# Reordering the first transfers, the rows of four modulation pieces and three output stores in a decoder trunk kernel

### Which function is being tuned?

```
mod = silu(c) @ ada_w + ada_b                     # 6 x 1024 columns: sh1 sc1 g1 sh2 sc2 g2
h   = x*(1+sc1) + sh1
z   = h @ w_in                                    # q, k, v, forget, conv B/C/h, pool, gates
att = forgetting attention(q, k, v, logf)         # samples: paged cache of 1024 rows
out = (g0*(att@w_a) + g1*(conv@w_c) + g2*(pool@w_p)) @ w_o
x   = LN1(alpha*x + g1*out)
h2  = x*(1+sc2) + sh2
y   = LN2(alpha*x + g2*((silu(a)*b) @ w_down)),   a, b = h2 @ w_gate_up
```

### What was edited?

The first slab is issued as two halves with a semaphore of their own (`first_in`). The identity is issued by POOL ahead of its memsets, no longer third on ScalarE's queue; the first memset makes the constant of the stand-in products. `WARM_UP` goes from 34 to 36. The rows of pieces 4, 5 and 6 come at steps 42, 78 and 110 of the value product (48, 84 and 114 before). Those of piece 7 leave it (step 140) and come before the query product's second tile, with the transpose before its fourth. ScalarE issues the stores of keys and values, and the loads of `poolw` and `xown`, after it has copied the first half of the convolution's C branch.

```diff
-ADA_IN_V = {48: 4, 84: 5, 114: 6, 140: 7}
+ADA_IN_V = {42: 4, 78: 5, 110: 6}
-WARM_UP = 34
+WARM_UP = 36
@@ sync
+            for i in range(2):
+                sp.dma_start(slab[0][:, 4 * i:4 * i + 4, :], a["ada"][0][:, 4 * i:4 * i + 4, :]).then_inc(s["first_in"], 16)
             for j in range(KD // 2):
-                load_slab(j)
+                if j:
+                    load_slab(j)
                 load_key_weights(2 * j)
@@ gpsimd
             link = Links(pool, s["pool_link"])
+            pool.dma_start(ident, a["cst"][:, C_ID:C_ID + P]).then_inc(s["id_in"], 16)
             G.memset(meanw[:, :], 1.0 / D).then_inc(s["consts"], 1)
@@ scalar
             act.dma_start(vec[:, :], a["vec"]).then_inc(s["vec_in"], 16)
-            act.dma_start(ident, a["cst"][:, C_ID:C_ID + P]).then_inc(s["id_in"], 16)
...
-            act.wait_ge(s["kown_done"], HP + 1)
-            act.dma_start(out["k_own"], kown[:, :, :]).then_inc(s["out_k"], 16)
-            act.wait_ge(s["v_ev"], 3 * KD)
-            act.dma_start(out["v_own"], val[:, KD - 1, :]).then_inc(s["out_v"], 16)
-            act.wait_ge(s["vs_ev"], 3)
-            act.dma_start(out["v_new"], vnew[:, :]).then_inc(s["out_vn"], 16)
             act.dma_start(blk[:, :], a["blk"]).then_inc(s["blk_in"], 16)
-            act.dma_start(poolw[:, :, :], a["poolw"]).then_inc(s["pw_in"], 16)
-            act.dma_start(ax[:, :, :], a["xown"]).then_inc(s["xown_in"], 16)
             act.wait_ge(s["e_pre"], 1)
             link(A.activation(et[:, :, :], et[:, :, :], ACT.Exp))
             A.activation(et[:, :, :], et[:, :, :], ACT.Ln, bias=1.0).then_inc(s["e_done"], 1)
+            modrow_copy(7)
+            def outputs():
+                ...
             for b in range(2):
                 act.wait_ge(s["cc_done"], b + 1)
                 A.copy(cc[:, 2 * b:2 * b + 2, :], pair(2 + 2 * b, CST + N)).then_inc(s["cc_ev"], 1)
+                if b == 0:
+                    outputs()
@@ tensor, slab_rows
-                pe.wait_ge(slab_in[k // 2 % SLAB_BUFS], 16 * (k // 2 // SLAB_BUFS + 1))
+                if k < 2:
+                    pe.wait_ge(s["first_in"], 32)
+                else:
+                    pe.wait_ge(slab_in[k // 2 % SLAB_BUFS], 16 * ((k // 2 + 1) // SLAB_BUFS))
@@ tensor, query product
-            gemm(("wq", 0), ..., before={1: lambda: ada_t(7)})
+            gemm(("wq", 0), ..., before={1: lambda: ada_rows(7), 3: lambda: ada_t(7)})
```

More of the change, by code:

```diff
@@ L292, in modcol @@
             return mod[:, j, i, c:c + 1]
-        names = """c_in vec_in id_in cst_in bf_in xown_in st_in ptab_in blk_in pw_in slab0_in slab1_in  wv0_in wv1_in
+        names = """c_in vec_in id_in cst_in bf_in xown_in st_in ptab_in blk_in pw_in slab0_in slab1_in first_in  wv0_in wv1_in
             wk0_in wk1_in wk2_in wk3_in x0_in x1_in x2_in x3_in x4_in x5_in x6_in x7_in
@@ L575, in _ @@
             A.activation(et[:, :, :], et[:, :, :], ACT.Ln, bias=1.0).then_inc(s["e_done"], 1)
+            modrow_copy(7)
+            def outputs():
+                act.wait_ge(s["kown_done"], HP + 1)
+                act.dma_start(out["k_own"], kown[:, :, :]).then_inc(s["out_k"], 16)
+                act.wait_ge(s["v_ev"], 3 * KD)
+                act.dma_start(out["v_own"], val[:, KD - 1, :]).then_inc(s["out_v"], 16)
+                act.wait_ge(s["vs_ev"], 3)
+                act.dma_start(out["v_new"], vnew[:, :]).then_inc(s["out_vn"], 16)
+                act.dma_start(poolw[:, :, :], a["poolw"]).then_inc(s["pw_in"], 16)
+                act.dma_start(ax[:, :, :], a["xown"]).then_inc(s["xown_in"], 16)
             for b in range(2):
@@ L1189, in _ @@
             own, own_c, own_p = hown[:, :, HALO:], hown[:, :, HALO - CST:], hown[:, :, :]
-            gemm(("wq", 0), 4, own, (0, 1), "q_done", ([v_evicted(12)], [v_evicted(13)]), before={1: lambda: ada_t(7)})
+            gemm(("wq", 0), 4, own, (0, 1), "q_done", ([v_evicted(12)], [v_evicted(13)]), before={1: lambda: ada_rows(7), 3: lambda: ada_t(7)})
             forget_t()
```

### What did one profiled run look like?

One profiled execution on the slowest core, in us unless ns is written; L12 is line 12 of the kernel. 1 busy time (PEld: TensorE's weight loads), 2 busy tenths in 40 slices (PEclk: granted clock), 3 DMA queues, 4 the chain that ended last, 5 costly groups with the idle time before them and its releaser, 6 DMA issues.

```text
span 441.1 us, 8323 instructions; the slowest of 8 cores (434.1 to 441.1 us)
## 1 busy us (share of the span) xinstructions
PE 422.7 (96%) x3627; PEld 392.6 (89%) x3627; DVE 203.1 (46%) x391; ACT 88.5 (20%) x187; POOL 33.9 (8%) x68
## 2 busy tenths in 40 slices
PE   8799999999998999899999999999999999999992
PEld 8576676999988999779997999997999999999992
DVE  0344559899682944684591563317550000000025
ACT  1232248321113330133013320004000000000004
POOL 0000000000002000533330000203000000000000
PEclk9699999999998999999999999999999999999998
DMA  6999971607855977606899999999933999997001
GB/s 214 324 303 304 285 241 46 245 1 263 309 194 178 347 275 279 244 16 238 298 331 317 345 346 333 339 328 345 359 149 117 334 325 327 343 346 309 1 0 52
DMA packets 16421, 109.70 MB, mean 249 GB/s; under 512 B 3736, under 2 KB 6496, under 8 KB 9856
## 3 DMA queue, kind: packets, MB, share of 16 engines
q1 hardware_dynamic: 14352, 102.77, 68.2%
q0 software_dynamic: 976, 4.85, 3.3%
q10 hardware_dynamic: 1056, 1.54, 1.0%
HBM read 107.37 MB, written 1.75 MB: 247 GB/s over the span
## 4 chain that ended last, share of the span: by engine, by line
PE 85%; DVE 6%; DMA 6%; ACT 2%; issue 1%; ACTq 0%; DVEq 0%
PE ps L1183 27%; PE ps L1382 17%; PE ps L1071 10%; PE ps L1394 9%; PE ps L1153 7%; DMA cst<-in_cst 3%; DMA slot<-in_ada 3%; PE ps L1359 2%; PE ps L1235 2%; PE ps L1058 2%; PE ps L1222 1%; DVE slot L765 1%; DVE adasum L765 1%; PE ps L1038 1%; PE ps L1326 1%; PE ps L1079 1%
## 5 line engine op out<-in xcount | busy, mean ns | idle before, releaser
L1183 PE MATMUL ps<-hown,slot 128*128 128x136 f32 (+2 forms) x704 | 85.0, 281 | 0.0
L1183 PEld LDWEIGHTS ps<-hown,slot 128*128 128x128 f32 x704 | 83.9, 190 | 0.5 <-issue 0.4
L1382 PE MATMUL ps<-h,slot 128*128 128x136 f32 x640 | 75.9, 279 | 0.0
L1382 PEld LDWEIGHTS ps<-h,slot 128*128 128x128 f32 x640 | 74.9, 190 | 0.2 <-issue 0.2
L984 DVE TENSOR_TENSOR ff<-ps,sil 128x272 f32<-128x272 f32 x11 | 4.9, 441 | 93.6 <-PE ps L1382 84.9
L1394 PE MATMUL ps<-ff,slot 128*128 128x136 f32 x352 | 42.6, 279 | 0.0
L1394 PEld LDWEIGHTS ps<-ff,slot 128*128 128x128 f32 x352 | 41.6, 190 | 0.0
L1153 PE MATMUL ps<-wvhi,hhi 128*128 128x260 f32 x128 | 36.7, 287 | 0.0
L765 DVE SCALAR_TENSOR_TENSOR slot<-slot,ct 128x512 f32<-128x512 f32 x49 | 36.5, 745 | 0.0
L765 DVE SCALAR_TENSOR_TENSOR adasum<-slot,ct,adasum 128x512 f32<-128x512 f32 x49 | 36.5, 744 | 0.0
L1153 PE MATMUL ps<-wvhi,hlo 128*128 128x260 f32 x128 | 36.3, 283 | 0.0
(11 more groups left out here) (227 smaller groups left out, 534.3 us busy)
## 6 DMA issues: line engine op xcount, KB each, us to landing
slot<-in_gu SPq DMA_DIRECT2D x11, 2048.0 KB, 18.6
slot<-in_ada SPq DMA_DIRECT2D x8, 2048.0 KB, 10.6
slot<-in_g SPq DMA_DIRECT2D x6, 2048.0 KB, 10.3
slot<-in_dn SPq DMA_DIRECT2D x11, 1024.0 KB, 15.8
slab<-in_ada SPq DMA_DIRECT2D x4, 2048.0 KB, 12.9
slot<-in_cv SPq DMA_DIRECT2D x3, 2048.0 KB, 11.5
slot<-in_br SPq DMA_DIRECT2D x3, 2048.0 KB, 15.4
hx<-in_x SPq DMA_DIRECT2D x8, 516.0 KB, 16.7
```

The costliest lines, as they stand in the source:

```text
L1183: m = mm(o, w[:, k, t * P:(t + 1) * P], x[:, k, :], start=k == 0, stop=k == depth - 1)
L1382: m = mm(ps[:, b, (t % 2) * N:(t % 2 + 1) * N], w[:, k, t * P:(t + 1) * P], h2[:, k, :], start=k == 0, stop=k == KD - 1)
```

### How long did it take before?

| | |
|---|---|
| three timed runs | 441.33, 441.53, 442.08 us (median 441.53) |
| profiled execution | 442.94 us; span of the slowest core 441.1 us |
| spans, cores 0 to 7 | 439.2, 435.3, 434.1, 437.6, 435.7, 441.1, 437.1, 438.2 us |
| busy on core 5 | PE 422.7 us (96%), DVE 203.1 (46%), ACT 88.5 (20%), POOL 33.9 (8%) |
| PE share of the chain that ended last | 85%; DVE 6%, DMA 6% |
| granted clock, 15 to 20 us | core 5 0.50; cores 0, 1, 3, 6 0.66; cores 2, 4, 7 1.00 |
| wait of line 1066 for `selc` | cores 0 to 7: 1.9, 2.0, 0.6, 2.7, 1.6, 1.7, 0.6, 2.0 us |
| wait of line 1038 for the sums | cores 0, 3, 4, 5, 6, 7: 1.6, 0.2, 1.2, 2.0, 1.6, 1.6 us; cores 1, 2 none |

### Did it help?

The kernel needs nearly the same time, 0.49% less.

The changed kernel takes 439.6 us in the median of nine runs (437.67 to 440.49), against 441.62 us for the kernel before. The ratio is 0.9951, with a 95% interval of 0.9936 to 0.9966: 2.0 us faster (441.62 - 439.6). The profiled execution took 440.0 us; its slowest core spans 438.2 us (441.1 before).

A forecast was written before the change was run, and what follows sets the result against it. TensorE, 96% busy on the slowest core, bounds the kernel. Terms 1.2 + 1 + 2.0 = 4.2 us on core 5, near 0.5 us on fast cores; the slowest falls some 3.3 us, to 438.2 us, range 435.8 to 441.2.

The forecast's parts named there:

- The rows of piece 7: Late in the value product: taken after the query product's first tile, the rows are ready and TensorE's 1.97 us wait goes.
- The outputs: ScalarE's five issues leave the window of the convolution weights; claimed to be off the path, with no gain counted.
- The rows of pieces 4 to 6: Value product: issued at earlier steps, these rows still have their sums ready 1 us or more ahead; no gain counted.
- The start: Before the first key product: shorter identity wait and full clock, 1.2 us and about 1 us on core 5, almost nothing on core 2.
- 1.2 us for the identity: Start, core 5: the identity on POOL's own queue comes before 14.7 us, cutting TensorE's 1.71 us wait; counted 1.2 us.
- 1 us for the clock: Start, core 5: a smaller gap avoids clock 0.50, where the second stand-in group took 3.76 us; counted about 1 us.
- the floor: Start: the first slice of x limits the gain; core 2 waited for it until 15.10 us.
- the strongest way to a slower kernel: Start: identity some 3 us later, at 17.7 us, holds the first modulation; kernel near 443 us; chance of slower 0.10.

### Why was the prediction right in its direction and too large in its size?

**What the change did.** It made the kernel 2.0 us faster (441.62 to 439.6 us, ratio 0.9951, interval 0.9936 to 0.9966). The main cause is that TensorE's waits for modulation piece 7 are gone, in the middle of the kernel. Between the products for the sample's keys and the first hidden product the cores took 233.8 to 237.4 us before, and 233.9 to 234.0 us after. With the later part of the change alone (the rows of the pieces and the outputs) the kernel took 440.31 us (ratio 0.9959, interval 0.9935 to 0.9984); with the new start alone (first slab in halves, identity on POOL's queue, 36 stand-in products of a constant in place of 34) it took 441.76 us (1.0, 0.9984 to 1.0015). Two waits of TensorE went: the one for VectorE's sums of modulation piece 7 at the end of the value product, 0.2 to 2.0 us on six of eight cores, and one for that piece's modulation before the forget transposes, 0.6 to 1.1 us on three cores.

**The rows of piece 7: right, and worth more than their wait.** The prediction priced the move of these rows into the query product at the wait, 1.97 us on the slowest core. The wait went on every core. On that core the middle fell from 237.4 to 234.0 us, by 3.4 us: 2.0 us of wait, and about 1.4 us with a granted clock that had been 0.95 from 130 to 165 us and is 1.00 now; the row products behind the wait had taken 0.55 us instead of 0.40. With the new start alone, a core that waited 2.1 us at this place again took 237.6 us, with a clock of 0.95 in the same stretch. The lower clock does not follow each such wait: another core of that execution waited 2.0 us, kept 1.00 and took 236.0 us.

**The outputs: wrong.** The prediction called the five issues on ScalarE's queue off the path. On core 0 four of them, with one more that stayed, kept ScalarE from the table load for Exp for 4.57 us, and Exp, Ln and then the modulation of piece 7 are in order behind them. Moving only these issues gave 441.34 us against 441.93 us (ratio 0.9981, interval 0.9962 to 0.9999), and the wait before the forget transposes, 1.1 us on core 0, was gone from all cores. The Trainium skill, "ScalarE: Activation LUTs", section "What ACT_TABLE_LOAD costs", gives about 1283 ns for one table load; the trace agrees, with 1.28 us each for the loads of Exp and of Ln. The two loads (2 x 1.28 us) are on the way to piece 7's modulation, so the issues in front of them delay it; TensorE waited for it on three of the eight cores.

**The rows of pieces 4 to 6: right that they bring nothing by themselves.** The prediction had only said that their sums are ready in time. Issued at the earlier steps alone, with piece 7 left where it was, the kernel took 442.02 us against 442.12 us (ratio 1.0002, interval 0.9982 to 1.0022), and three cores kept a wait for piece 7's sums of up to 1.7 us.

**The start: the failed step.** The prediction counted 1.2 us for the identity and 1 us for the clock on the slowest core, and took 15.10 us, when x's first slice was there on the core that began its key product first, as the floor. The wait and the low clock went as described: in place of the wait for the identity, 0.6 to 2.7 us before, 0.5 us for ScalarE's copy were left on all cores, and the second stand-in group ran at full clock everywhere, 2.03 us instead of 3.76 us on what had been the slowest core. But the slice of x came at 17.1 to 17.3 us on three cores, TensorE stood idle for 2.3 to 2.6 us in place of the waits that had gone, and on those cores the granted clock from 20 to 60 us was 0.96 to 0.97. The slowest core reached the products for the sample's keys at 72.4 us, against 71.9 us before: the 2.2 us of this term measured nothing. What the prediction named as the strongest way to a slower kernel, an identity that lands at 17.7 us from POOL's queue, did not come either: VectorE had made its product of the identity by 13.1 us on every core. The trace of before already had two cores whose first modulation waited for x until 16.7 us; the slow cores, and not the quickest, should have set the floor.

The new start also has a price that the prediction did not count. The stand-in products now begin at 2.3 us, not 1.0, and there are more of them; they end at 12.5 us or later on most cores. On the four cores of the changed kernel that did not wait for x (0, 3, 5 and 6) the sample's keys come 56.1 us after the first product with the slab, which follows the last stand-in without a wait. With the later part alone the quickest core began its slab products at 11.2 us and reached the sample's keys at 67.4 us; with the new start no core of a kernel with all its bytes was there before 68.5 us. The slowest core decides the time and waits for x instead, so this should have cost nothing here; fewer stand-ins were not tried.

That the transfers hold the slow cores, and not something else of theirs, was shown by taking bytes away. With 1 MB of the first slab left out, all cores reached the same point at 68.0 to 69.5 us and the slowest core spanned 436.1 us, in place of 438.2 us. In four more executions without that megabyte cores 4 to 7 spanned 433.9 to 435.3 us (16 spans), where 19 of their 44 spans in the changed kernel were longer. With 1 MB of the first slab only put behind x, x came sooner, but the rest of the slab and the next one were waited for, 2.8 us on one core, and the time was 441.19 us (ratio 0.9995, interval 0.9972 to 1.0019).

**The sum.** The prediction added up 4.2 us on the slowest core of the trace (1.2 for the identity, 1 for the clock, 2.0 for the wait for piece 7) and took 3.3 us of it for the kernel, from 441.5 to 438.2 us; measured were 2.0 us, to 439.6 us. The start's term of 2.2 us fell away, and the middle gave more than its 2.0 us on the slowest profiled core. Over all executions the middle is worth less than 3.4 us. A reason that fits is that the core with the slowest start is not always the one with the longest middle: with the new start alone, the core with the slowest start (72.1 us) had a middle of 235.3 us, and the core with the longest middle (237.6 us) a start of 69.5 us.

**What stays open.** How much of the later part belongs to piece 7's rows and how much to the outputs is only bounded: the later part alone gave 440.31 us, the outputs alone 441.34 us, and the intervals of their ratios overlap. The move of piece 7 with the outputs left in place was not tried. Why only some waits of about 2 us were followed by a lower clock was not found. Which cores get their x late changes from run to run, and the reason for that was not found either.

### What carries over to other kernels?

With eight cores the slowest one is the time: read the landing that will be the next bound on the core where it comes latest, not on the best one, before pricing a wait in front of it. A wait that is removed only moves the engine to the next arrival; at this kernel's start, sending 1 MB later only changed which transfer was waited for (2.8 us for slabs on one core), and only sending less helped. Transfer issues on a compute engine's queue took that engine's time here (4.57 us in a row): look what stands behind them in its order, in this kernel two table loads and a modulation that TensorE waits for.

### What did the runs show that was not expected?

The conditioning vector (8 KB on ScalarE's queue, issued at 0.75 us) became usable much sooner. Its Silu began at 10.3 to 12.3 us before, and at 7.0 to 9.2 us after, with the identity on POOL's queue and the first slab in two halves; which of the two did it was not tried. With the first slab's transfer cut by columns, 1 KB instead of 2 KB in one piece, it began at 2.93 us on all cores, as soon as its table was loaded. With 1 MB of that slab left out, and the rest still in pieces of 2 KB, it began at 6.8 to 8.7 us, so the shape mattered there and not the size. So the time of this small transfer depended on the shape of the large one on the other queue: over 6 us for 8 KB, or about 2. The Trainium skill, "DMA: Bandwidth & Descriptors", section "Queues, rings and completion order", says that each engine takes turns between the queues and drains a whole packet of one before it switches; that fits, though no run here shows the turns.

A gap in TensorE's work sometimes cost more than its length. In the changed kernel, where the first key products of core 2 waited 2.28 us for x, the 16 products of the next half piece took 1.89 us instead of 1.04 us, and from the first key product to the products for the sample's keys that core took 53.4 us (18.84 to 72.22) where core 0, with a gap of 0.25 us, took 51.9 us (16.78 to 68.63). The granted clock from 20 to 60 us was 0.96 and 1.00. With the new start alone, one core waited 2.12 us at this place and had 0.96, another waited 1.85 us and had 1.00.
